# Waits carried by the instructions in a hybrid decoder step on eight cores

## Chip, cores and metric

The kernel runs on all 8 cores of one Trainium2 chip. Each core does the same program on its own share of the batch: one prompt of 2048 tokens and 16 sample rows of 8 tokens. The cores don't talk to each other. The metric is the device time of the slowest core, in microseconds (us).

## What is computed

One step of a one-layer decoder. After an RMS norm and one input projection, the columns go to two groups of heads side by side: a gated linear attention in chunks of 64 (4 heads, each with a carried 64 x 128 state) and an S5 state space model (32 groups of 16 channels, 64 complex states each). Both results are normed, joined, projected, normed and added to the input; then comes a SwiGLU feed-forward part.

```python
h = rms_norm(x, g_pre_mix); proj = h @ w_in
q, k, v, g, gk_lr, u = jnp.split(proj, cuts, axis=-1)
lg = jax.nn.log_sigmoid((gk_lr @ w_gk2 + b_gk)) / GLA_GATE_NORM
o, S = gla_chunked(qh, kh, vh, lgh, S, chunk)          # per segment
o_gla = rms_norm(o_gla, gla_norm) * jax.nn.silu(g)
y5, h_re, h_im = s5_scan(u, s5r0, s5i0, ...)           # diagonal complex scan
y5 = jax.nn.gelu(y5); y5 = y5 * jax.nn.sigmoid(y5 @ w_s5_glu); y5 = rms_norm(y5, s5_norm)
x = x + rms_norm(jnp.concatenate([o_gla, y5], axis=-1) @ w_o, g_post_mix)
h = rms_norm(x, g_pre_ffn)
x = x + rms_norm((jax.nn.silu(h @ w_gate) * (h @ w_up)) @ w_down, g_post_ffn)
```

## The kernel before

The program has three parts. **Setup** (to about 260 us of the profiled execution) loads and casts the weights of the mixer and works out the S5 tables on DVE. **Stage one** goes over ten blocks: the 16 meta tokens, the 128 sample tokens, and eight prompt blocks of 256 tokens, about 140 us each. A block's stages are A (norm, transposes, input projection), B (linear attention), C and D (S5 input and scan; the scan is a chain of DVE operations, five to a step), E (S5 output, GELU, GLU, norm) and F (output projection, residual, store). B and D of one block are interleaved with A of the next. **Stage two** (from about 1650 us) is the feed-forward part, over four groups of 512 tokens and one of 128; its weights were cast to bf16 in DRAM by POOL's transfers during stage one.

All order is made by the class `Sched`. The program calls `S.op(engine, fn, reads, writes)` or `S.dma(...)` for each operation; `_deps` (line 46) looks up the last writer of what is read, and the last writer and all readers of what is written, as pairs of a semaphore and a value, and drops those that this engine has waited for before (`seen`). An operation of PE does not wait for PE's own earlier ones, except where `pe` asks for it with `selfwait`; the other engines wait for their own semaphore too. `_commit` (line 67) books the operation as last writer or reader. Every engine has one semaphore, raised by 1 by each operation; each transfer channel has one, raised by 16.

`emit` (line 117) then writes out each engine's list. Line 133 emits one separate wait instruction for every pair, then the operation:

```python
for (k, v) in waits:
    eng.wait_ge(sems[k], v)
if fn is not None:
    ins = fn(eng)
    ins.then_inc(sems[inc[0]], inc[1])
```

The wait instruction runs on the engine's sequencer; in the trace it is EVENT_SEMAPHORE at line 133 on DVEq, ACTq, PEldq, SPq or POOLq. Operations are made by helpers, so their lines in the profile are those of the helpers: 237 and 239 the matmuls of `pe` (several matmuls to one operation, and only the last raises the semaphore), 251 `act`, 254 `tt`, 258/259 `ts`, 262 `stt`, 266/267 `cp`, 276 `dma`. ACT's table loads are in no line of the kernel: the compiler puts one where the next activation needs another set of functions.

Of the kernel before, what the change touches and what calls it, by code (L numbers as in the profile page):

```python
# [26 lines left out]
class Buf:  # L27
    def __init__(self, name):
        self.name = name
        self.last_w = None  # L30
        self.readers = []
        self.chan = None


class Sched:
    ENGS = ["pe", "act", "dve", "pool", "sp"]

    def __init__(self, nc):
        self.nc = nc
        self.ops = {e: [] for e in self.ENGS}  # L40
        self.count = {e: 0 for e in self.ENGS}
        self.seen = {e: {} for e in self.ENGS}
        self.nchan = 0
        self.chan_count = {}

    def _deps(self, eng, reads, writes):
        deps = []
        for b in reads:
            if b.last_w is not None:
                deps.append(b.last_w)  # L50
        for b in writes:
            if b.last_w is not None:
                deps.append(b.last_w)
            deps.extend(b.readers)
        seen = self.seen[eng]
        d = {}
        for (k, v) in deps:
            if k == "pe" and eng == "pe":
                continue
            if seen.get(k, 0) >= v:  # L60
                continue
            d[k] = max(d.get(k, 0), v)
        for k, v in d.items():
            seen[k] = v
        return list(d.items())

    def _commit(self, ev, reads, writes):
        for b in writes:
            b.last_w = ev
            b.readers = []  # L70
        for b in reads:
            if b not in writes:
                b.readers.append(ev)
                if len(b.readers) > 64:
                    dd = {}
                    for (k, v) in b.readers:
                        dd[k] = max(dd.get(k, 0), v)
                    b.readers = list(dd.items())

    def op(self, eng, fn, reads=(), writes=(), selfwait=False):  # L80
        waits = self._deps(eng, reads, writes)
        if selfwait and self.count[eng] > 0:
            waits = [w for w in waits if w[0] != eng] + [(eng, self.count[eng])]
        self.count[eng] += 1
        ev = (eng, self.count[eng])
        self.ops[eng].append((waits, fn, (eng, 1)))
        self._commit(ev, reads, writes)
        return ev

    def dma(self, eng, fn, reads=(), writes=(), chan=None):  # L90
        waits = self._deps(eng, reads, writes)
        if chan.chan is None:
            chan.chan = "dma%d" % self.nchan
            self.nchan += 1
            self.chan_count[chan.chan] = 0
        self.chan_count[chan.chan] += 16
        ev = (chan.chan, self.chan_count[chan.chan])
        self.ops[eng].append((waits, fn, (chan.chan, 16)))
        self._commit(ev, reads, writes)
        return ev  # L100

    def barrier(self):
# [14 lines left out]
    def emit(self):  # L117
        nc = self.nc
        with contextlib.ExitStack() as es:
            sems = {}  # L120
            for e in self.ENGS:
                sems[e] = es.enter_context(nc.semaphore("s_" + e))
            for k in self.chan_count:
                sems[k] = es.enter_context(nc.semaphore("s_" + k))
            block = es.enter_context(nc.Block())
            engmap = {"pe": block.tensor, "act": block.scalar, "dve": block.vector,
                      "pool": block.gpsimd, "sp": block.sync}

            def mk(ename):
                def body(eng):  # L130
                    for (waits, fn, inc) in self.ops[ename]:
                        for (k, v) in waits:
                            eng.wait_ge(sems[k], v)
                        if fn is not None:
                            ins = fn(eng)
                            ins.then_inc(sems[inc[0]], inc[1])
                return body
            for e in self.ENGS:
                if self.ops[e]:
                    engmap[e](mk(e))  # L140
# [40 lines left out]
def build_nc():  # L181
# [45 lines left out]
    def pe(mms, reads, writes, skip=False, selfwait=False):  # L227
        bases = frozenset(int(m[1].base_partition()) for m in mms)
        assert len(bases) == 1, "mixed PE row-tile positions in one group"
        if bases != pe_last_bases[0]:  # L230
            selfwait = True
        pe_last_bases[0] = bases
        def fn(e, mms=mms, skip=skip):
            ins = None
            for (o, l, r, st, sp_) in mms:
                if skip:
                    ins = e.matmul(o, lhsT=l, rhs=r, start=st, stop=sp_, skip_group_check=True)  # L237
                else:
                    ins = e.matmul(o, lhsT=l, rhs=r, start=st, stop=sp_)  # L239
            return ins  # L240
        return S.op("pe", fn, reads, writes, selfwait=selfwait)

    def act(out, in_, func, reads, writes, bias=None, scale=None, accum=None):
# [9 lines left out]
    def tt(eng, out, a, b, op, reads, writes):  # L253
        return S.op(eng, lambda e: e.tensor_tensor(out, a, b, op), reads, writes)  # L254
# [23 lines left out]
    def asel(ap, pattern, base, cm, buf, op=ALU.is_ge, fill=0.0):  # L278
        return S.op("pool", lambda e: e.affine_select(out=ap, in_=ap, pattern=pattern, compare_op=op,
                                                     fill=fill, base=base, channel_multiplier=cm),  # L280
                    [buf], [buf])
# [60 lines left out]
    stg = AR.alloc([768], F32, parts=16); b_stg = Buf("stg")  # L342
    memset("pool", stg, 0.0, [b_stg])
    dma("sp", stg[0:8, 0:128], g_pre_mix.rearrange("(k p) -> k p", p=128), [], [b_stg], b_stg)
    dma("sp", stg[0:8, 128:256], g_pre_ffn.rearrange("(k p) -> k p", p=128), [], [b_stg], b_stg)
    dma("sp", stg[0:4, 256:384], s5_d.rearrange("(k p) -> k p", p=128), [], [b_stg], b_stg)
    dma("sp", stg[0:4, 384:512], s5_norm.rearrange("(k p) -> k p", p=128), [], [b_stg], b_stg)
    dma("sp", stg[0:16, 512:640], a_re.rearrange("(k p) -> k p", p=128), [], [b_stg], b_stg)
# [200 lines left out]
    for ft in range(4):  # L549
        bk, bb_ = pbank()  # L550
        mms = []
        kv = bk[:, 0:16 * T5].rearrange("p (t j) -> p t j", t=T5)
# [595 lines left out]
```

## Time and profile before

| | |
|---|---|
| time, median of 3 runs | 2369.66 us (2368.44 to 2371.74) |
| profiled execution, span of its slowest core | 2378.4 us (cores: 2357.4 to 2378.4) |
| instructions | 26048 |
| PE busy | 1289.6 us (54%), 8808 matmuls |
| DVE busy | 785.2 us (33%), 1667 instructions |
| ACT busy | 677.0 us (28%), 1296 instructions, 85 of them table loads of 1283 ns |
| POOL busy | 52.7 us (2%) |
| transfers | 110 MB, 46 GB/s on average |

A share of busy time is a mean over three parts with different limits, so it says little here by itself. The chain of the work that ended last is followed back from the end: at each step to what released it. A piece of it called "issue" is time in which nothing that the profile shows was waited for; a piece on DVEq, ACTq, PEq or SPq is an instruction of that engine's sequencer. A granted clock of 1.00 is TensorE's upper level (2.4 GHz), 0.50 its lower (1.2 GHz).

### The profile page before, as it was taken

How to read it: one execution, taken by the hardware profiler on the slowest of the kernel's cores; microseconds unless marked ns; L12 is line 12 of the kernel's file. 1: busy time of each engine (PE TensorE's matmuls, PEld its weight loads, DVE VectorE, ACT ScalarE, POOL GpSimd, SP SyncE). 2: the span in 40 equal slices, each digit the busy share in tenths (PEclk: the TensorE clock that was granted, in tenths of full speed). 3: DMA queues.
4: the chain of work that ended last, by engine and by line, in shares of the span. 5: the costliest groups of instructions: out<-in, count | busy, mean ns of one | idle time of the engine just before them, and what ended most of it. 6: DMA issues, size and time to landing. Idle time of an engine off the chain costs nothing.

```text
span 2378.4 us, 26048 instructions; the slowest of 8 cores (2357.4 to 2378.4 us)
## 1 busy us (share of the span) xinstructions
PE 1289.6 (54%) x8808; PEld 784.2 (33%) x8808; DVE 785.2 (33%) x1667; ACT 677.0 (28%) x1296; POOL 52.7 (2%) x146
## 2 busy tenths in 40 slices
PE   0004545026555564655557465624297496793985
PEld 0004444024334342433435243312143242341434
DVE  0064201124536344453534436363122112122121
ACT  0210313124333252333424233222311312213112
POOL 0320001000000000000000000000000000000000
PEclk9999957556666776666667666757599698896997
DMA  0520894311010010101001010101542102002011
GB/s 17 168 65 0 102 129 75 70 34 36 1 54 1 17 37 0 54 1 53 1 4 51 0 54 1 36 1 35 179 129 85 53 1 97 10 18 89 1 54 37
DMA packets 42534, 110.03 MB, mean 46 GB/s; under 512 B 10121, under 2 KB 18674, under 8 KB 40450
## 3 DMA queue, kind: packets, MB, share of 16 engines
q1 hardware_dynamic: 38098, 90.80, 12.3%
q0 software_dynamic: 1472, 17.30, 5.8%
q8 instruction: 72, 1.18, 0.2%
q10 hardware_dynamic: 2832, 0.26, 0.1%
q14 instruction: 60, 0.49, 0.1%
HBM read 105.31 MB, written 37.63 MB: 60 GB/s over the span
## 4 chain that ended last, share of the span: by engine, by line
PE 46%; ACT 15%; DMA 15%; DVE 13%; issue 8%; SPq 1%; DVEq 1%; ACTq 0%; POOL 0%; POOLq 0%
PE bank L239 41%; DVE arena L254 7%; ACT arena L251 6%; PE bank L237 5%; ACT arena L266 4%; DMA arena<-wd_bf 2%; DVE arena L262 2%; ACT L251 2%; DMA arena<-sgla 2%; DMA arena<-wu_bf 2%; DMA arena<-xp 2%; DVE arena L258 2%; DMA arena<-w_in 1%; DMA arena<-x_scratch 1%; DMA arena<-s_c_re 1%
## 5 line engine op out<-in xcount | busy, mean ns | idle before, releaser
L239 PE MATMUL bank<-arena 128*128 128x512 bf16 (+13 forms) x7036 | 1148.7, 331 | 895.5 <-DVE arena L254 186.4
L239 PEld LDWEIGHTS bank<-arena 128*128 128x128 bf16 (+7 forms) x7036 | 690.5, 124 | 1345.2 <-issue 1038.6
L254 DVE TENSOR_TENSOR arena<-arena 128x256 f32<-128x256 f32 (+7 forms) x824 | 356.2, 436 | 361.3 <-ACT arena L251 262.7
L251 ACT ACTIVATE arena<-bank 128x512 f32<-128x512 f32 (+7 forms) x355 | 171.1, 487 | 586.3 <-PE bank L239 570.0
L237 PE MATMUL bank<-arena 128*64 128x64 bf16 (+6 forms) x1772 | 144.4, 273 | 180.2 <-ACT arena L266 169.5
L251 ACT ACTIVATE arena<-arena 128x1 f32<-128x1 f32 (+7 forms) x188 | 100.1, 533 | 263.8 <-DVE arena L262 107.0
L237 PEld LDWEIGHTS bank<-arena 128*64 128x64 bf16 (+2 forms) x1772 | 94.0, 124 | 235.4 <-issue 222.3
L254 DVE TENSOR_TENSOR arena<-arena,bank 128x512 bf16<-128x512 f32 (+1 forms) x110 | 66.9, 608 | 284.5 <-PE bank L239 266.6
L262 DVE SCALAR_TENSOR_TENSOR arena<-arena,bank 64x128 f32<-64x128 f32 (+2 forms) x232 | 82.5, 356 | 208.5 <-PE bank L239 159.2
L251 ACT ACT_TABLE_LOAD x85 | 109.1, 1283 | 89.1 <-PE bank L239 60.4
L266 ACT CAST arena<-bank 64x256 bf16<-64x256 f32 (+7 forms) x166 | 70.1, 422 | 141.9 <-PE bank L239 139.9
L266 ACT CAST arena<-arena 64x512 bf16<-64x512 f32 (+3 forms) x75 | 61.6, 831 | 151.9 <-DMA arena<-sgla 94.3
L258 DVE TENSOR_SCALAR arena<-bank,arena 128x128 bf16<-128x128 f32 (+2 forms) x108 | 39.0, 361 | 169.8 <-ACT arena L1060 136.0
L804 DVE RECIPROCAL arena<-arena 128x512 f32<-128x512 f32 x17 | 57.0, 3353 | 93.9 <-ACT arena L251 93.9
L254 DVE TENSOR_TENSOR arena<-bank,arena 128x256 bf16<-128x256 f32 (+3 forms) x52 | 31.0, 597 | 110.8 <-ACT arena L251 70.4
L262 DVE SCALAR_TENSOR_TENSOR arena<-arena 64x512 bf16<-64x512 bf16 (+3 forms) x72 | 41.9, 583 | 70.9 <-ACT arena L251 65.6
L266 ACT COPY arena<-bank 128x256 f32<-128x256 f32 (+6 forms) x58 | 29.3, 504 | 109.9 <-DVE arena L267 75.7
L266 ACT COPY arena<-arena 128x32 f32<-128x32 f32 x74 | 16.1, 217 | 138.9 <-DVE arena L254 138.1
L267 DVE COPY arena<-bank 128x256 f32<-128x256 f32 (+5 forms) x51 | 24.4, 481 | 92.0 <-PE bank L239 64.0
L262 DVE SCALAR_TENSOR_TENSOR arena<-bank,arena 128x512 f32<-128x512 f32 x68 | 51.0, 751 | 8.3 <-DVE arena L1092 0.9
L258 DVE TENSOR_SCALAR arena<-arena 128x256 f32<-128x256 f32 (+6 forms) x35 | 15.8, 452 | 94.6 <-DMA arena<-w_in 91.7
L1060 ACT ACTIVATE arena<-bank,arena 128x128 bf16<-128x128 f32 x68 | 25.0, 368 | 44.3 <-DVE arena L258 28.1
(29 smaller groups left out, 216.7 us busy)
## 6 DMA issues: line engine op xcount, KB each, us to landing
arena<-x_scratch SPq DMA_DIRECT2D x34, 512.0 KB, 4.4
arena<-xp SPq DMA_DIRECT2D x32, 512.0 KB, 4.2
x_scratch<-arena SPq DMA_DIRECT2D x17, 512.0 KB, 2.9
arena<-w_in SPq DMA_DIRECT2D x8, 1032.0 KB, 9.5
yp<-arena SPq DMA_DIRECT2D x16, 512.0 KB, 3.1
wg_bf<-w_gate POOLq DMA_DIRECT2D x8, 704.0 KB, 12.7
wu_bf<-w_up POOLq DMA_DIRECT2D x8, 704.0 KB, 13.2
wd_bf<-w_down POOLq DMA_DIRECT2D x22, 256.0 KB, 4.2
```

The costliest lines, as they stand in the source:

```text
L237: ins = e.matmul(o, lhsT=l, rhs=r, start=st, stop=sp_, skip_group_check=True)
L239: ins = e.matmul(o, lhsT=l, rhs=r, start=st, stop=sp_)
L251: return S.op("act", lambda e: e.activation(out, in_, func, **kw), reads, writes)
L254: return S.op(eng, lambda e: e.tensor_tensor(out, a, b, op), reads, writes)
L258: return S.op(eng, lambda e: e.tensor_scalar(out, a, s1, None, op0), reads, writes)
L262: return S.op(eng, lambda e: e.scalar_tensor_tensor(out, in0, sc, in1, op0, op1), reads, writes)
L266: return S.op("act", lambda e: e.copy(out, in_), reads, writes)
L267: return S.op(eng, lambda e: e.tensor_copy(out, in_), reads, writes)
L804: S.op("dve", lambda e, o=rst[:, :, 0:ntok]: e.reciprocal(o, o), [b_rst], [b_rst])
L1060: m_=gpf_col[:, kt_:kt_ + 1]: e.mul(o, i_, m_), [bb_, b_gcol], [b_h2T])
```

## The change

An operation's last wait is no longer a separate instruction: it is set on the operation's instruction itself (for `pe`, on the first of its matmuls). Other waits of the same operation stay separate and stand ahead of it. Barriers, which have no operation, keep all theirs.

Besides, `Sched` now remembers for every event what its engine had waited for by then (`known`). When the waits of an operation are put together, those whose event knows the most come first; each also marks what its event knows as seen, so that a later wait which is implied by it is left out, for this operation and for later ones of the engine.

```diff
+        self.known = {}
...
-        for k, v in d.items():
+        out = {}
+        for k, v in sorted(d.items(), key=lambda kv: -len(self.known.get(kv, ()))):
+            if seen.get(k, 0) >= v:
+                continue
+            out[k] = v
             seen[k] = v
-        return list(d.items())
-
-    def _commit(self, ev, reads, writes):
+            for k2, v2 in self.known.get((k, v), {}).items():
+                if seen.get(k2, 0) < v2:
+                    seen[k2] = v2
+        return list(out.items())
+
+    def _commit(self, ev, reads, writes, eng=None):
+        self.known[ev] = dict(self.seen[eng])
...
-                        for (k, v) in waits:
+                        last = waits[-1:] if fn is not None else []
+                        for (k, v) in waits[:len(waits) - len(last)]:
                             eng.wait_ge(sems[k], v)
-                        if fn is not None:
-                            ins = fn(eng)
-                            ins.then_inc(sems[inc[0]], inc[1])
+                        if fn is None:
+                            continue
+                        got = fn(eng)
+                        first, ins = got if isinstance(got, tuple) else (got, got)
+                        for (k, v) in last:
+                            first._wait_ge(sems[k], v)
+                        ins.then_inc(sems[inc[0]], inc[1])
...
-            ins = None
+            first = ins = None
             for (o, l, r, st, sp_) in mms:
...
+                first = first or ins
-            return ins
+            return first, ins
```

## Rows read from the trace of the kernel before

**Rows 1.** The page: its head, and the chain's shares by engine.

```profile
span 2378.4 us, 26048 instructions; the slowest of 8 cores (2357.4 to 2378.4 us)
...
PE 46%; ACT 15%; DMA 15%; DVE 13%; issue 8%; SPq 1%; DVEq 1%; ACTq 0%; POOL 0%; POOLq 0%
```

**Rows 2.** Windows: stretch, length, busy us of PE, PEld, DVE, ACT, POOL, clock, DMA.

```profile
1030.00:1059.00 29.00, 7.06 (x44) 4.92 (x45) 17.38 (x49) 7.73 (x19) 0.00 (x0) 0.50 0.00 1
...
1879.80:1996.60 116.80, 115.79 (x528) 51.88 (x528) 24.29 (x37) 21.40 (x41) 0.00 (x0) 0.99 0.08 28
```

**Rows 3.** Chain, one handoff on DVE: start, length in us, what.

```profile
1050.60 0.03 issue
1050.63 0.02 DVEq L133
1050.65 0.04 issue
1050.70 0.29 DVE arena L254
```

**Rows 4.** Timeline, the next DVE instruction: start, length in us, what.

```profile
1050.91 0.33 DVE L262 SCALAR_TENSOR_TENSOR arena<-arena,bank 64x128 f32<-64x128 f32 x1
```

**Rows 5.** Chain, two waits in a row on DVE.

```profile
1050.03 0.02 DVEq L133
1050.05 0.05 issue
1050.10 0.02 DVEq L133
```

**Rows 6.** Line 133 by engine: count, duration in ns (min/median/max), first and last start.

```profile
L133 DVEq EVENT_SEMAPHORE  x2109: 21/21/21, 16.3 to 2374.6; - x192
L133 ACTq EVENT_SEMAPHORE  x1656: 17/17/17, 25.6 to 2374.5; - x184
L133 PEldq EVENT_SEMAPHORE  x757: 51/51/51, 13.4 to 2374.6; - x190
L133 SPq EVENT_SEMAPHORE  x326: 17/17/17, 4.0 to 2374.5; - x163
```

**Rows 7.** Chain, first and last wait instruction of SP, DVE and ACT.

```profile
4.00 0.02 SPq L133
...
16.33 0.02 DVEq L133
...
25.62 0.02 ACTq L133
...
2318.91 0.02 SPq L133
...
2366.39 0.02 ACTq L133
...
2370.47 0.02 DVEq L133
```

**Rows 8.** Chain, pieces before a PE operation, first and last of both lengths.

```profile
13.33 0.25 issue
...
159.49 0.14 issue
...
2328.79 0.25 issue
...
2355.47 0.14 issue
```

**Rows 9.** Timeline, table loads on ACT; in brackets the idle time before.

```profile
149.56 1.28 ACT L251 ACT_TABLE_LOAD   x1 [6.94 <-DVE arena L259]
...
1017.10 1.28 ACT L251 ACT_TABLE_LOAD   x1 [0.55 <-PE bank L239]
...
1077.13 1.28 ACT L251 ACT_TABLE_LOAD   x1 [2.21 <-DVE arena L254]
...
2366.44 1.28 ACT L251 ACT_TABLE_LOAD   x1 [0.34 <-DVE arena L254]
```

More of the change, by code:

```diff
@@ L86, in op @@
         self.ops[eng].append((waits, fn, (eng, 1)))
-        self._commit(ev, reads, writes)
+        self._commit(ev, reads, writes, eng)
         return ev
@@ L98, in dma @@
         self.ops[eng].append((waits, fn, (chan.chan, 16)))
-        self._commit(ev, reads, writes)
+        self._commit(ev, reads, writes, eng)
         return ev
```

## The prediction

> **What bounds the kernel now.** I read the page first. The profiled execution spans 2378.4 us; the chain of work that ended last gives PE 46% of it, ACT 15%, DMA 15%, DVE 13%, and 8% to "issue", time in which an engine waited for nothing that the profile shows [rows 1]. No engine is full, so the kernel is a chain of handoffs with PE as its longest link. The windows tell where this is so [rows 2]. In a prompt block, the 29 us at 1030 to 1059 have DVE busy for 17.38 us, ACT for 7.73 and PE for 7.06: latency alone. In the feed-forward part, 1879.8 to 1996.6 has PE busy for 115.79 of 116.80 us: there a cheaper wait can bring nothing. The eight prompt blocks (some 140 us each) and the setup before them are where the change can act; of the feed-forward part, only the 40 us between two PE bursts, and of the stretches in which the chain runs through transfers, only their handoffs.
>
> Then I read the chain piece by piece. A handoff on DVE looks like this [rows 3]: 0.03 us after the producer's end, 0.02 us of the wait instruction (line 133, on DVE's sequencer), 0.04 us until the instruction starts: 0.09 us in all. Where an instruction needs no wait, nothing of this is paid: line 262's instruction starts at 1050.91 [rows 4], while the one before it, begun at 1050.70 and 0.29 us long [rows 3], runs until 1050.99. With two waits in a row the second adds its own 0.02 us and 0.05 more [rows 5]. The instructions of line 133 last 21 ns on DVE, 17 on ACT and SP, 51 on PE; with POOL's 166 they are 5014 in all [rows 6]. An operation has up to three waits; counted in the lists that the code makes before the change, 3536 operations have one or more, so that many can be carried, and 1478 at most are left, 161 of them the barriers'.
>
> **The change part by part.** (a) The last wait of each instruction moves into the instruction. (b) A wait is left out where another one implies it. (c) Waits are put in another order, the one that implies most first. Neither data nor tiles nor the order of work change, and no wait is added: what stood behind a wait on its queue still stands behind it. That holds for SP's and POOL's transfers too; POOL is on the chain with 0% [rows 1], so its waits I cost at nothing (their cover is the whole of stage one; uncovered, 166 times 17 ns is 2.8 us).
>
> I counted what lies on the chain, over the whole span. DVE's wait instruction occurs 609 times, ACT's 462 times, SP's 127 times (first and last of each in [rows 7]); 97 of DVE's and 57 of ACT's are followed by a second one with nothing but an issue piece between. Of the PE handoffs, 129 cost 0.14 us, and 57 cost 0.24 or 0.25 us (first and last of each in [rows 8]). The 0.10 us between them I read as one more wait (51 ns of its own and about as much to get going again).
>
> No instruction of the trace of before carries a wait, so its cost is bounded by these rows.
> 1. *A single wait on DVE or ACT.* 609 - 97 + 462 - 57 = 917 handoffs. If carrying takes away the wait instruction and the issue behind it, each saves 0.02 + 0.04 = 0.06 us: 55 us. If the start takes as long after the semaphore as it does now, it saves nothing: 0. I take 0.04, nearer to the upper end, since the instruction is then already at its engine and only the start itself is left: 36.7 us.
> 2. *A second wait.* 97 x 0.07 + 57 x 0.06 = 10.2 us (rows 5 for DVE; 17 ns and 0.04 us for ACT). Of two waits one is carried, and where one implies the other no separate instruction is left, so I take it whole; 0 if the carried one costs what the separate one did.
> 3. *PE.* 129 x 0.05 (the wait's own 51 ns; between 0 and the 0.10 of a second wait) + 57 x 0.10 = 12.2 us, at most 18.6.
> 4. *SP.* 127 x 0.03 = 3.8 us, half of 17 ns and 0.04 us each; 0 to 7.6. The transfer itself starts no earlier than its semaphore.
> 5. *ACT's table loads.* This part is in no line of the diff. A load now starts only after the wait of the instruction it serves: at 1077.13 ACT had idled for 2.21 us on DVE, then loads for 1.28 us, then computes [rows 9]. If the wait sits in the instruction behind the load, the load runs in that idle time. On the chain are 21 loads with idle time ahead of them (149.56 the first, 2366.44 the last); the smaller of idle and 1.28 us, summed, is 24.8 us: two in each of eight blocks, one at its full 1.28 and one at 0.93 to 1.28, and five others. Seven more stand as the one at 1017.10 does, with 0.55 us idle (one with 0.27): 3.6 us. Together 28.4 us; 0 if the load still waits. Loads that follow directly on ACT's own work (1.28 us each) stay as they are.
>
> Sum: 36.7 + 10.2 + 12.2 + 3.8 + 28.4 = 91.3 us of 2378.4; the upper ends give 55 + 10.2 + 18.6 + 7.6 + 28.4 = 120 us. The profiled span lies 8.7 us (0.4%) above the median of 2369.66, so the share of 3.84% is taken of that: 91 us, **2279 us**. What is late next in the blocks are the same instructions closer together, since the chains beside this one are made of the same handoffs; between the PE bursts it is the norm and its transposes, which also shrink; in the bursts it is PE, and nothing moves.
>
> One rule speaks against items 1 and 2. Rows 3 and 4 put a dependent DVE instruction 0.09 us behind its producer's end, and an independent one 0.08 us ahead of it. The Trainium skill, VectorE: DVE Perf Modes, section "The DRAIN you can't avoid", says that eight copies took 13.88 us with a semaphore after each and 13.88 us with one after the last only: the semaphore costs nothing extra, so count operations, not semaphores. By that rule only the loads would be left, as the third rival has it; the rows so far speak for a cost, though they show a separate instruction and not what carrying it leaves of it.
>
> For item 5 the trace shows every load behind the wait, and none beside a carried one. The Trainium skill, ScalarE: Activation LUTs, section "Step-by-step: what each stage is for", says that the compiler places the load right before its ACTIVATE. By that the load stands ahead of a wait that is carried, and item 5 holds; no run here shows it yet.
>
> **The rivals.**
> - *The loads still wait* (the compiler hands the wait to the load, since it belongs to the same instruction). For it: in the trace before, loads always stand behind the wait. Against: nothing but the order of instructions holds them there. Items 1 to 4 remain, 62.9 us: **2307 us**.
> - *PE's clock gains too.* In the 29 us of rows 2 the granted clock is 0.50 (1.2 GHz) with PE 7.06 us busy. If tighter handoffs kept it at the upper level there, at most half of this is saved, 3.5 us in each of eight blocks: 28 us more, **2251 us**. Against: the stretch shrinks by few per cent, and PE stays mostly idle in it.
> - *The handoff is as long as before.* What looks like the price of the wait is the way from semaphore to start, and only the loads move: 28.4 us, **2341 us**.
> - *It doesn't do what it says*: the carried waits are split off again into separate instructions, loads behind them. Then only implied waits go, which were done long before: **2367 us**, not to be told from no change.
> - *Slower.* A carried wait is looked at in the engine's queue, and the way from semaphore to start is longer there than by a separate instruction. The place are the 917 single handoffs. Items 2 to 5 bring 54.6 us, so it decides from 0.06 us more on each, 0.15 us instead of the 0.09 of rows 3. At 0.20 us, 917 x 0.11 - 54.6 = 46 us more: **2416 us**. Against: no handoff on DVE or ACT with one wait takes that long in the rows; for it: none was measured with a carried wait.
>
> **How the numbers follow.** Chances: forecast 0.55, loads still wait 0.14, clock 0.10, handoff as before 0.12, not as it says 0.04, slower 0.05. The range goes from 2235 us (the upper ends' 120 us and about half of the clock's 28) to 2345 us (the third rival, and 0.2% for what a measurement of this kernel can tell from no change). It leaves out the last two rivals and the far end of the clock's. Faster by over 0.2%: 0.55 + 0.14 + 0.10 + 0.12 = 0.91; within 0.2%: 0.04; slower: 0.05.
>
> **What would show it.** The rows of line 133 fall from 5014 to some 1500 or fewer; on DVE a handoff of 0.09 us becomes one of about 0.05, on PE 0.14 becomes about 0.09 and the 0.24 vanish; table loads start right behind ACT's last work and end before the input is there; the 29 us stretch shrinks by about 5%, a PE burst of 116.8 us stays within 1%. If the wait rows fall and the gaps stay at 0.09, item 1 was wrong; if loads still show idle time ahead of them and the consumer straight behind, item 5. The forecast as a whole fails if the blocks keep their 140 us: then the chain beside this one was as long and not made of handoffs.

## The result, and the profile after

The changed kernel takes **2220.11 us** (median), beside 2369.05 us for the kernel before on the same chip: 149 us less. The ratio is 0.936, 95% interval [0.9347, 0.9378], so 6.4%; runs in which one die shows a lower granted clock and takes longer are left out of this and every other ratio. The direction was forecast; the size was not: 91 us had been predicted, and 2220 lies below the range's lower end of 2235.

The page's head and its chain by engine, after; they answer to [rows 1]:

```profile
span 2215.3 us, 21999 instructions; the slowest of 8 cores (2202.8 to 2215.3 us)
...
PE 49%; DMA 17%; ACT 16%; DVE 15%; issue 2%; SPq 1%; POOL 0%; DVEq 0%; ACTq 0%; POOLq 0%
```

"issue" fell from 8% to 2%, and DVEq from 1% to 0%. Adding up all pieces of both chains gives the same in us:

| us on the chain | before | after |
|---|---|---|
| issue | 196.1 | 49.4 |
| DVEq and ACTq | 24.6 | 1.4 |
| ACT's table loads | 55.7 | 52.6 |
| PE | 1099 | 1084 |
| DMA | 358 | 372 |
| DVE and ACT (without loads) | 616 | 628 |

The span is 163 us shorter, and issue and wait pieces are 170 us less; everything else nearly cancels out. PE's 15 us have to do with its clock (below), and in part with the 71 matmul records that are missing from the trace of after. Some more of DVE, ACT and transfers is now what ends last, since the chain runs through them where it ran through waits.

The separate waits that are left (now line 143; a wait that is carried is part of its operation's instruction). Columns as in [rows 6], to which these answer; POOL's are the fifth line:

```profile
L143 ACTq EVENT_SEMAPHORE  x479: 17/17/17, 87.3 to 2211.6; - x160
L143 DVEq EVENT_SEMAPHORE  x422: 21/21/21, 84.1 to 2211.6; - x141
L143 PEldq EVENT_SEMAPHORE  x50: 51/51/51, 229.3 to 2211.6; - x50
L143 SPq EVENT_SEMAPHORE  x49: 17/17/17, 99.4 to 2211.6; - x49
L143 POOLq EVENT_SEMAPHORE  x36: 17/17/17, 226.7 to 2211.6; - x36
```

That is 1036 of 5014. By the lists that the code makes, 3368 waits are carried and the other 610 are left out as implied, 53 of them at barriers. What this does to a handoff stands in the chain of after, in the scan of the S5 part (start, length in us, what):

```profile
1080.96 0.02 issue
1080.99 0.23 ACT arena L281
1081.21 0.02 issue
1081.24 1.23 DVE arena L269 x3
...
1084.85 0.04 issue
1084.89 0.65 PE bank L253 x4
```

A handoff to DVE or ACT is one piece of 0.02 us. To DVE it was three pieces of 0.03, 0.02 and 0.04 in [rows 3], and to ACT of 0.02, 0.02 and 0.04. To PE it is 0.04 or 0.05 us (203 times on the chain) where [rows 8] had 0.14 and 0.25. Where an operation still has a separate wait beside the carried one, the old length is back, in the same profile:

```profile
989.10 0.03 issue
989.12 0.02 DVEq L143
989.14 0.04 issue
989.19 0.49 DVE arena L277
```

ACT's table loads, timeline of after (in brackets the idle time before), and their group on the page (its last number is the idle time in front of all of them). They answer to [rows 9]; the page of before had 89.1 us of idle time in front of the same 85 loads:

```profile
1117.08 1.28 ACT L266 ACT_TABLE_LOAD   x1
1119.08 1.06 ACT L266 ACTIVATE arena<-arena 128x1024 f32<-128x1024 f32 x1 [0.72 <-DVE arena L269]
...
L266 ACT ACT_TABLE_LOAD x85 | 109.1, 1283 | 1.5
```

The load starts right behind ACT's own work; then ACT idles until DVE has delivered, and the activation starts at once. Before, it idled first and loaded afterwards.

By stages, start to start of the same piece of work: setup 228.3 to 212.7 us, the meta and sample blocks and the first prompt block's way in 410.6 to 383.7, seven prompt blocks 965.0 to 871.8, the way out of them 194.8 to 185.5, feed-forward 579.7 to 561.6. The prompt blocks give 57% of the gain, 13.3 us each. Inside the long PE bursts nothing moved: in 54 us of one, PEld did 24.46 us of work with 250 weight loads in both kernels (1900 to 1954 before, 1750 to 1804 after).

One prompt block before, then one after (stretch, length, busy us of PE, PEld, DVE, ACT, POOL, granted clock, DMA share, GB/s), from the start of one stage E to the next:

```profile
1059.46:1199.71 140.25, 80.70 (x630) 54.34 (x628) 64.56 (x138) 52.08 (x98) 0.00 (x0) 0.67 0.07 23
```

```profile
975.33:1101.63 126.30, 75.94 (x626) 52.40 (x628) 64.41 (x138) 52.17 (x99) 0.00 (x0) 0.69 0.08 26
```

DVE and ACT are busy for the same time. PE is busy for 4.8 us less at a mean granted clock of 0.69 instead of 0.67 (four matmul records are missing after; in blocks of the changed kernel run again, with all 630, PE is busy for 76.6 us, which is 4.1 less). On the chain of these two blocks, issue and wait pieces fall from 13.9 to 3.1 us and PE from 76.8 to 69.9, while ACT and DVE rise by 3.7. Over the six full prompt blocks the time falls by 82.7 us, and issue and wait pieces on the chain by 69.6.

### The profile page after: what moved, and what is told of

It reads as the page before. It is cut to its first block, busy times and chain, and to the rows that moved or that the text cites. A ratio compares the mean times of both kernels' runs of the same rounds, so it can differ in the third digit from the quotient of the medians.

```text
span 2215.3 us, 21999 instructions; the slowest of 8 cores (2202.8 to 2215.3 us)
## 1 busy us (share of the span) xinstructions
PE 1261.0 (57%) x8737; PEld 774.2 (35%) x8808; DVE 785.4 (35%) x1667; ACT 677.3 (31%) x1296; POOL 52.5 (2%) x146
## 4 chain that ended last, share of the span: by engine, by line
PE 49%; DMA 17%; ACT 16%; DVE 15%; issue 2%; SPq 1%; POOL 0%; DVEq 0%; ACTq 0%; POOLq 0%
PE bank L253 43%; DVE arena L269 7%; ACT arena L266 6%; PE bank L251 6%; ACT arena L281 4%; DVE arena L277 3%; DMA arena<-wd_bf 3%; DMA arena<-sgla 3%; DMA arena<-wu_bf 2%; ACT L266 2%; DMA arena<-xp 2%; DVE arena L273 2%; DMA arena<-w_in 1%; DMA arena<-xs 1%; DMA arena<-s_c_re 1%
## 5 line engine op out<-in xcount | busy, mean ns | idle before, releaser
L253 PE MATMUL bank<-arena 128*128 128x512 bf16 (+14 forms) x6965 | 1118.6, 325 | 785.4 <-DVE arena L269 170.4
L253 PEld LDWEIGHTS bank<-arena 128*128 128x128 bf16 (+7 forms) x7036 | 680.1, 123 | 1215.9 <-DVE arena L269 177.2
## 6 DMA issues: line engine op xcount, KB each, us to landing
wu_bf<-w_up POOLq DMA_DIRECT2D x8, 704.0 KB, 13.3
```

## Experiments

Two theories had to be told apart, and a third thing sized. **Price theory**: what is saved is the time that the sequencer stands at a separate wait in front of the work: 0.07 us on DVE, 0.06 on ACT and 0.10 on PE for every handoff on the chain. **Count theory**: 4049 fewer instructions on the sequencers are what helps. And **the clock**: PE holds the upper level (2.4 GHz) for longer, and this is a share of the gain by itself. All ratios are to the kernel before, timed beside on the same chip. 0.001 is 2.4 us.

### One part alone

e1 keeps the old rule of which waits are needed, and carries the last one:

```diff
-        for k, v in sorted(d.items(), key=lambda kv: -len(self.known.get(kv, ()))):
-            ...
+        for k, v in d.items():
+            seen[k] = v
+        return list(d.items())
```

> The last wait is carried, but implied waits are kept (the dependence rule of the kernel before). Price theory (nearly all of the gain is the price of a handoff, which carrying lowers from 0.09 to 0.02 us on DVE and ACT and from 0.14 to 0.05 on PE): only second waits come back, some 100 to 200 of them on the chain at 0.06 to 0.10 us, so 2228 to 2238 us. Rival, implied waits bring much of the gain: over 2250 us.

Measured: 0.944 [0.9368, 0.9513]; 1478 separate waits are left. 51 handoffs to PE on its chain are back at 0.14, those that have a second wait under the old rule. So carrying alone brings most of it, and the implied waits are worth some 0.008 (19 us, though with an interval of 17 us to either side). The blocks say it more sharply: its six full prompt blocks take 129.6 to 129.7 us, where the changed kernel's take 126.3.

e2 is the other half: implied waits left out, the rest all separate.

```diff
-                        last = waits[-1:] if fn is not None else []
+                        last = []
```

> Implied waits are left out as in the changed kernel, but all that are left are separate instructions. Price theory: the 0.09 us handoffs stay, and only second waits go, above all PE's 57 double handoffs (0.10 us each) and a part of the 154 on DVE and ACT (0.06 to 0.07 each): 6 to 16 us less than before, 2353 to 2363 us. Rival, implied waits bring much of the gain: under 2330 us.

Measured: 0.991 [0.9875, 0.9944], 21 us. The 0.24 and 0.25 before PE have gone (183 handoffs of 0.14), and 610 separate waits with them. This is a little more than forecast; the two halves, 0.056 and 0.009, add up to the whole 0.064.

### Engine by engine

On top of e2, only one engine's operations carry their waits:

```diff
-                        last = waits[-1:] if fn is not None else []
+                        last = waits[-1:] if fn is not None and ename == "dve" else []
```

> Implied waits left out; of what is left, only DVE's operations carry their last wait. Price theory: 609 waits on the chain at 0.07 us (0.09 to 0.02) are 43 us, on top of the 0.9% that leaving out implied waits gave: ratio to before 0.973. Rival, the gain comes only when all handoffs shrink together (the clock of PE rises earlier then): under half of that, ratio over 0.982.

Measured: 0.9766 [0.9746, 0.9786], so 0.0144 (34 us) beyond e2.

The same with "act":

> The same with ACT's operations alone carrying. Price theory: 462 waits on the chain at 0.065 us are 30 us, and the table loads ahead of their waits 23 us (what keeping their waits separate cost): 53 us, ratio to before 0.969. Rival, a joint effect: ratio over 0.980.

Measured: 0.9654 [0.9625, 0.9683], 0.0256 (61 us) beyond e2; the table loads are part of it.

The same with "pe":

> The same with PE's operations alone carrying. Price theory: 186 handoffs on the chain at 0.095 us are 18 us, ratio to before 0.983. If PE's carried waits also keep its clock up by themselves (the granted clock between 1001 and 1030 us into the span of before was 0.74, 0.98 and 0.83, and 0.94 to 1.00 in the same work of the changed kernel), 30 us more, ratio 0.971.

Measured: 0.9812 [0.9793, 0.9831], 0.0098 (23 us) beyond e2; the 30 us more from PE's clock did not come by this alone. All three lengths stand side by side in its chain, PE's carried (0.05) and DVE's and ACT's separate ones (0.09 and 0.08):

```profile
1051.00 0.03 issue
1051.03 0.02 DVEq L143
1051.05 0.04 issue
1051.10 1.24 DVE arena L269
1052.33 0.02 issue
1052.35 0.02 ACTq L143
1052.37 0.04 issue
1052.41 1.05 ACT arena L281
1053.46 0.05 issue
1053.51 3.31 PE bank L253 x16
```

The same with SP and POOL, the queues that issue transfers:

> The same with only SP's and POOL's transfers carrying. Price theory: 127 of SP's waits on the chain at 0.05 us are 6 us, ratio to before 0.988. Rival, transfers handed on earlier shorten the stretches in which the chain runs through them (DMA 15% of it): ratio under 0.985.

e8 gave one usable time only (2354.47 us), and so no ratio. The same kernel was run again:

> The same kernel as e8: implied waits left out, and only the operations of SP and POOL (the queues that issue transfers) carry their last wait; DVE, ACT and PE keep theirs as separate instructions. Price theory: 127 handoffs of SP on the chain at up to 0.06 us each lie above what e2 gives, most of it beside other work in the blocks, so 2 to 4 us below e2's 0.991: ratio 0.989 to 0.990. Rival, a carried wait costs a transfer's issue as much as a separate one: ratio 0.991, as e2. Rival, POOL's and SP's transfers start so much earlier that the long transfers of the setup move: under 0.987.

Measured: 0.9917 [0.9883, 0.9951], e2's own value. A transfer's wait, carried or not, makes no difference that these runs can tell (the interval is 8 us to either side).

### The table loads alone

Everything as in the changed kernel, but an activation that needs another set of functions than the one before keeps its last wait separate (86 waits more):

```diff
+        sep = tab is not None and tab != act_tab[0]
...
-                    for (waits, fn, inc) in self.ops[ename]:
-                        last = waits[-1:] if fn is not None else []
+                    for n_, (waits, fn, inc) in enumerate(self.ops[ename]):
+                        last = waits[-1:] if fn is not None and (ename, n_) not in self.sep else []
```

> As the changed kernel, but an ACT operation that needs another table set keeps its last wait as a separate instruction, so that the load stands behind the wait again. If the loads brought what the prediction's item 5 says (28 us), 2248 us. Rival: the loads still take 52.5 us on the changed kernel's chain against 55.6 before, so hiding them brought little and 2223 to 2228 us comes out, the few us being these 85 handoffs themselves.

Measured: 0.946 [0.9388, 0.9533], about 23 us more than the changed kernel, with 18 to either side; at 0.06 us each, the 86 handoffs themselves can be 5 us of it. The blocks are sharper again: four of its six full prompt blocks take 129.7 to 129.8 us beside 126.3, at a granted clock of 0.70 beside 0.69. The timeline of e3 has the loads behind their waits again, and the page has 84.7 us of idle time in front of them:

```profile
1143.60 1.28 ACT L275 ACT_TABLE_LOAD   x1 [2.06 <-DVE arena L278]
1144.90 1.06 ACT L275 ACTIVATE arena<-arena 128x1024 f32<-128x1024 f32 x1
...
L275 ACT ACT_TABLE_LOAD x85 | 109.1, 1283 | 84.7 <-PE bank L256 58.3
```

### The price of standing against the number of instructions

Two kernels add a separate wait ahead of each of DVE's 1524 operations that carry one. In e4 it is on a value that was reached long before; in e10 it is the operation's own wait, put separately and then carried as well. The number of instructions is the same; only in e10 does the sequencer stand.

```diff
                         last = waits[-1:] if fn is not None else []
+                        if ename == "dve" and last:
+                            eng.wait_ge(sems["pool"], 1)
```

> As the changed kernel, with one more separate wait, on a value long reached, ahead of each DVE operation that carries one (some 1500). Theory that a separate wait costs only because the sequencer stands at it and can hand nothing on to the engine: the sequencer runs ahead, these waits are done while the engine works, and 2220 to 2225 us comes out. Rival, every wait instruction costs its time wherever it stands: 609 on the chain at 0.02 to 0.07 us, 2232 to 2263 us.

```diff
                         last = waits[-1:] if fn is not None else []
+                        if ename == "dve":
+                            for (k, v) in last:
+                                eng.wait_ge(sems[k], v)
```

> As the changed kernel, but ahead of each DVE operation its own last wait stands once more as a separate instruction, so that DVE's sequencer stands at it again; as many instructions are added as in the run with waits long reached (e4). Theory that standing is what costs: a handoff on DVE is 0.09 us again and DVE's whole share is lost, 34 to 43 us, ratio to before 0.950 to 0.955. Rival, instructions cost by their number: the same as e4, 0.934 to 0.937.

Run beside e10 was the changed kernel once more:

> The changed kernel itself, to be compared with the next two on one chip: ratio to before 0.936.

Measured: e9 0.9355 [0.9332, 0.9377], as the first time; e4 0.9337 [0.9262, 0.9412], no cost to be seen; e10 0.9563 [0.9546, 0.9581], 0.0208 or **49 us** slower than e9. A prompt block of e4, then one of e10:

```profile
980.05:1106.32 126.27, 76.58 (x630) 52.35 (x628) 64.44 (x138) 52.15 (x99) 0.00 (x0) 0.69 0.08 26
```

```profile
743.22:873.08 129.86, 76.83 (x630) 52.24 (x628) 64.46 (x138) 52.03 (x99) 0.00 (x0) 0.70 0.08 25
```

e4's block takes as long as the changed kernel's 126.30; e10's takes 3.6 us more with PE just as busy (all six of its full blocks take 129.0 to 131.4). In e10's chain the 0.09 us are back on DVE, and on DVE only:

```profile
990.31 0.03 issue
990.34 0.02 DVEq L144
990.36 0.04 issue
990.41 0.44 DVE arena L272
990.84 0.02 issue
990.87 0.23 ACT arena L284
```

So the count theory falls, for DVE's waits, on which it was tried. The chain of e10 has 613 more DVEq pieces than the changed kernel's (653 and 40); at 0.07 us each that is 43 of the 49 us, and the other 6 are within the intervals.

### The clock

e2 has two blocks with the same instructions and the same kind of handoffs, at different clocks:

```profile
1051.63:1191.30 139.67, 79.84 (x629) 53.71 (x628) 64.54 (x138) 52.05 (x98) 0.00 (x0) 0.66 0.08 23
1191.30:1327.11 135.81, 77.22 (x630) 52.80 (x628) 64.45 (x138) 52.06 (x98) 0.00 (x0) 0.69 0.07 24
```

The block at 0.69 is 3.9 us shorter than the one at 0.66, with PE busy for 2.6 us less, so blocks alike but for the clock can differ by that much. The mean clock does not settle it, though: the block behind these, also at 0.69, took 137.64 us. In the changed kernel all six full blocks take 126.28 to 126.30 us at 0.69. Where the clock differs most is the stretch between stage E's elementwise work and the scan. Before, in three parts, then the same parts after, then after's scan:

```profile
1001.00:1010.00 9.00, 7.62 (x54) 5.69 (x53) 5.59 (x18) 3.29 (x9) 0.00 (x0) 0.74 0.01 2
1010.00:1019.80 9.80, 6.88 (x64) 6.24 (x64) 5.30 (x16) 5.13 (x11) 0.00 (x0) 0.98 0.00 1
1019.80:1030.00 10.20, 7.68 (x47) 5.27 (x47) 6.82 (x11) 7.08 (x10) 0.00 (x0) 0.83 0.00 1
```

```profile
1051.40:1058.10 6.70, 5.63 (x48) 4.56 (x48) 5.17 (x16) 2.78 (x7) 0.00 (x0) 0.94 0.01 2
1058.10:1067.00 8.90, 6.65 (x61) 6.11 (x62) 5.29 (x16) 4.91 (x11) 0.00 (x0) 1.00 0.00 0
1067.00:1075.40 8.40, 6.17 (x45) 4.32 (x46) 6.30 (x9) 7.02 (x10) 0.00 (x0) 1.00 0.00 0
1075.40:1101.60 26.20, 7.17 (x47) 5.05 (x47) 17.81 (x51) 8.46 (x20) 0.00 (x0) 0.51 0.00 1
```

Before, the clock reaches the upper level at about 1006 and falls back to the lower at about 1019, for some 3 us. As it falls PE is busy for 0.09 of 2 us; the next 2 us, all busy, run at the lower level:

```profile
1018.00:1020.00 2.00, 0.09 (x2) 0.12 (x3) 0.00 (x0) 1.76 (x4) 0.00 (x0) 0.84 0.00 0
1020.00:1022.00 2.00, 2.00 (x13) 1.50 (x12) 0.00 (x0) 1.41 (x2) 0.00 (x0) 0.50 0.00 0
```

After, it stays at the upper level until the scan. The scan itself is at the lower level (0.50 and 0.51) in both.

e11 asks whether more of this is to be had: 15 matmuls of 512 columns per block, into a bank that nobody reads, behind stage E's elementwise steps.

```diff
-        act(av, yv, AF.Square, [b_y5], [b_tA])
+        fill(act(av, yv, AF.Square, [b_y5], [b_tA]))
...
-        S.op("dve", lambda e, o=tB[:, 0:ntb]: e.reciprocal(o, o), [b_tB], [b_tB])
+        fill(S.op("dve", lambda e, o=tB[:, 0:ntb]: e.reciprocal(o, o), [b_tB], [b_tB]), 4)
```

> As the changed kernel, with 15 matmuls of 512 columns a block added (their results are thrown away), each group behind one of the elementwise steps of stage E in which PE has nothing to do. On TensorE's clock: in the changed kernel PE runs these and the next stages at a granted 0.50 to 0.81. If the clock is worth what the blocks suggest (in e2, blocks alike in instructions take 135.8 us with 77.2 us of PE busy and 139.8 us with 81.2), PE's stretches behind the fillers shrink by 3 to 6 us a block, 25 to 50 us in all: ratio to before 0.915 to 0.925. Rival, the clock has no part in the time: the fillers only stand in the way of the real matmuls, ratio 0.936 to 0.945.

Measured: 0.9344 [0.9322, 0.9366], the changed kernel's value. The expected 25 to 50 us did not come, though the clock did rise (core 1: 0.781, beside 0.762 in e9; its span 2206.3 beside 2210.9 us). The blocks of that core show that some of it did. Two of them, alike in instructions, from one long reciprocal of stage B (line 824) to the same one of the next block:

```profile
943.80:1069.80 126.00, 82.83 (x646) 53.10 (x644) 64.40 (x139) 52.03 (x99) 0.00 (x0) 0.72 0.08 26
1069.80:1193.00 123.20, 79.88 (x646) 52.25 (x644) 64.40 (x139) 51.99 (x99) 0.00 (x0) 0.74 0.08 26
```

At 0.74 the block is 3 us shorter than e9's 126.3, at 0.72 hardly. The seven blocks took cores 0 to 3 between 856.7 and 869.8 us, beside 871.5 to 873.0 in e9: 2 to 15 us less. In core 1 these were 12 us, but its first prompt block began 14.5 us later than in e9, and 7 of these were lost in the setup, in which the fillers have no part. The slowest core, which sets the time, was no faster.

The clock's share of the change is therefore estimated, not measured. By the chain, the six full blocks lose 82.7 us, 69.6 of them issue and wait pieces, which leaves 13 for all else (9 with e9, whose trace has all of its matmuls in these blocks but two). The parts timed one by one (0.009 + 0.0144 + 0.0256 + 0.0098 = 0.059) leave 0.005, 12 us, for what they do only together; but e2 stands in three of these differences, and the uncertainty is some 20 us. The two blocks of e2 would give more, up to 3.9 us a block. An estimate from these figures is 10 to 20 us. A kernel with the new handoffs and the old clock was not tried.

## Why the prediction was wrong

The mechanism was right in every part but SP's: no load waits any more, no carried wait is split off again, and handoffs with a carried wait became shorter on DVE, ACT and PE. So four of the five rivals fell whole, and the sizes were off. Parts measured, beside the sum:

| part | forecast us | measured us | from |
|---|---|---|---|
| single handoffs on DVE and ACT | 36.7 | 72 | e5 + e6 - e3: 34 + 61 - 23 |
| second and implied waits (item 2, and the 57 of item 3) | 15.9 | 21 | e2 |
| PE, one carried wait | 6.5 | 23 | e7 |
| SP | 3.8 | about 0 | e12 beside e2 |
| table loads | 28.4 | 23 | e3 |
| parts together | 91.3 | 139 | |
| whole | 91.3 | 151 (0.0637 of 2369.66) | |

**Item 1 is the step that failed**, in its price and in its count. *The price* was the choice of 0.04 us from between 0 and 0.06, "since the instruction is then already at its engine and only the start itself is left". No row stood behind that start: I took it for 0.02 us of the issue piece, and nothing of it is left. The rows of after give 0.07 for DVE (0.09 to 0.02) and 0.06 for ACT (0.08 to 0.02), so DVE's is even above the upper end, which took the piece ahead of DVE's wait instruction, 0.03 us, for fixed. A row of before hinted at this: where no wait stood between two instructions, there was no gap at all [rows 4], though the second of them needed nothing of the first. At these prices the 917 handoffs give 512 x 0.07 + 405 x 0.06 = 60 us.

*The count* was short. The whole chain of before has 720 wait instructions of DVE, 560 of ACT and 135 of SP, and 140 and 70 second waits, where the prediction has 609, 462, 127, 97 and 57. Its numbers come out exactly when the chain is read in stretches of 40 us, of each the 195 longest pieces: in seven of the 60 stretches the chain has more pieces (201 to 301), and what is lost are the shortest, the waits. So there were 580 + 490 = 1070 single handoffs, and 580 x 0.07 + 490 x 0.06 = 70 us, beside the 72 that the ratios give (with some 25 to either side). Of the 35 us that item 1 was short, some 23 are the price and 10 the count; the 609 and 462 in the expectations of e5 and e6 are short in the same way.

**Item 3** had the right ends and the wrong choice: 0.05 was taken because the wait's own instruction is 51 ns; what is saved is 0.09 to 0.10, as with the second wait. And the 57 handoffs with two waits lose both: one as implied, which turns 0.24 into 0.14 (e2 has 183 of these), the other by carrying. Each of them saves 0.195 and not the 0.10 that I counted. 183 x 0.095 is 17 of the 23 us that e7 gives; the other 6 are within the intervals.

**Item 2** and **item 5** held (21 beside 15.9, or 19.7 with the right count; 23 beside 28.4, inside an interval of 18). Item 5's rule in the Trainium skill, ScalarE: Activation LUTs, section "Step-by-step: what each stage is for", agrees with the trace: the load stands right before its activation and ahead of the wait that this one carries; idle time before loads went from 89.1 to 1.5 us. **Item 4**, SP, brought nothing to be seen: e12 is at e2's value.

With the prices that were measured and the whole chain's counts, the prediction's sum would have been some 135 us (70, 14, 23, 0 and 28 for items 1 to 5, the loads as forecast) and the time 2235 us, the lower end of its range. The 14 us from there to 2220 are of the size of the estimate for PE's clock, which the sum left out.

**The rivals.** That a handoff is as long as before (2341 us) is refuted by every handoff row of after. The rule behind it, in the Trainium skill, VectorE: DVE Perf Modes, section "The DRAIN you can't avoid", that a semaphore costs nothing extra, agrees with the trace for a wait that is already satisfied (e4), and not for one in a separate instruction at which the sequencer stands (e10, 49 us). PE's clock rival was right that there is a share, at the wrong place: the 29 us of scan stayed at 0.50 and 0.51, and most of PE's gain (busy for 22.2 us before, 18.5 after) lies in the 24 to 29 us ahead of it. It had been held apart from the forecast as a case of its own, while in truth it comes with it; its 28 us are above the estimate of 10 to 20.

**What would show it**: the separate waits fell below 1500 (1036), PE's long handoffs vanished, loads start behind ACT's own work, a burst stays as it was, all as forecast. DVE's handoff was to be 0.05 (0.02), PE's 0.09 (0.05), and the scan was to shrink by 5% (29.0 to 26.2 us, 10%): these three rows are the same error in the price, seen in the rows themselves.

## What to carry to other kernels

In a kernel that is a chain of small operations on several engines, count the handoffs on the chain that ended last, and not the instructions: here a separate wait that a sequencer stands at cost 0.07 us on DVE, 0.06 on ACT and 0.10 on PE, and one that is satisfied long before cost nothing. Put one wait of each operation into its instruction (here the last of its list) and leave out those that another implies; on ACT this also moves table loads into idle time that was there anyway. When bounding a saving by pieces of a row, ask of every piece whether it goes too: a piece that is called fixed needs a row of its own. And count on the whole chain: a view that keeps the longest pieces loses first the short ones that are being counted.

## What the runs showed of the hardware

- An instruction that carries its wait starts 0.02 us after its producer's end on DVE and ACT. That is no more than what passed, before, from a producer's end to the start of the separate wait instruction alone (0.02 or 0.03).
- To PE a handoff with a carried wait is 0.04 to 0.05 us, twice that of DVE or ACT.
- Blocks with the same instructions and handoffs took 139.67 and 135.81 us in one run (e2), at a granted clock of 0.66 and 0.69. In e11 two blocks alike took 126.00 and 123.20, at 0.72 and 0.74. A block's time is not fixed by its instructions alone.
- A higher mean clock of PE need not show in the time: with 0.781 instead of 0.762 on core 1, seven blocks were 12 us shorter, the core's span 4.6 us, and the slowest core's time the same (e11).
